# RWKV-7 recurrence in an encoder layer: 64x64 products per head and chunk in place of block-diagonal 128x128 ones, two chunks per turn, token shift moved to the projection

### What is the reference?

```python
xs = p + (p_prev - p) * mu                   # token shift; p = 1792 projected rows, p_prev one token earlier
r, k, v, xw, xa, xg = jnp.split(xs, ...)     # then decay w, gate a, kk from small matmuls
def step(S, inp):
    sa = jnp.einsum("bhvk,bhk->bhv", S, kk_t)
    S = (S * w_t[:, :, None, :]
         - sa[..., None] * (kk_t * a_t)[:, :, None, :]
         + v_t[..., None] * k_t[:, :, None, :])
    return S, jnp.einsum("bhvk,bhk->bhv", S, r_t)
```

### What does the change do?

The recurrence takes 128 tokens, two chunks, per turn, so there are 16 turns with 240 filling matmuls in each of the first 14. Every head's matrices are 64x64, the even head in partitions 0 to 63 and the odd head in 64 to 127, without zeros; each product of 128x128 becomes, for a pair of heads and a chunk, two matmuls of 64 rows, 64 columns and 64 moving columns, issued in turn to the upper-left and lower-right quadrant of the array. The steps that carry the state (`RH`, `R2`, `SA`, `O`, `S`) run once per chunk; all others once for both. Identity transposes become products with an identity. VectorE and ScalarE instructions now span 512 elements instead of 256 where they worked on tokens, and 512 as before where they worked on the padded matrices. The token shift leaves the turn: in the stage of the first 14 tiles ScalarE copies the block out of PSUM, VectorE subtracts and mixes it, and the SyncE queue stores it. A semaphore increment on TensorE (`waited`) stands behind each group of its waits.

```diff
@@ constants @@
 C = 64
-NCH = SEQ // C
+CH = 2
+T = CH * C
+NCH = SEQ // T
+FILL_AT = {"g": 70, "bon": 45, "KtT": 8, "BtT": 8, "L4": 7, "X3": 8, "yt": 7, "Y2": 7, "Y4T": 7,
+           ("RH", 0): 3, ("R2", 0): 3, ("SA", 0): 4, ("S", 0): 3, ("RH", 1): 4, ("R2", 1): 4, ("SA", 1): 4, ("S", 1): 48}
+HEADS = (slice(0, 64), slice(64, 128))
@@ Projection @@
+    def mix(self, dve, raw, rt):
...
+            dve.wait_ge(self.stored[u % 2], 8 * NB * (rt - par) + 16 * (u // 2) + 16)
+            self.out_s.wait(dve, b, rt + 2)
...
+                ins = dve.tensor_tensor(out[:, 1:BW], now[:, 0:BW - 1], now[:, 1:BW], ALU.subtract)
...
+            self.mix_s.done(dve.scalar_tensor_tensor(out=out, in0=out, scalar=mu, in1=now, op0=ALU.mult, op1=ALU.add), ("mixed", b))
@@ Rwkv @@
-        self.praw = sb("rows_in", [P, RT, C + 1])
-        self.xs = sb("rows_mixed", [P, RT, C])
-        self.KR = sb("kap_rho_wide", [P, NP, 2, P])
+        self.xs = sb("rows_mixed", [P, RT, T])
+        self.KR = sb("kap_rho", [P, 2, NP, T])
...
+    def waited(self, pe):
+        pe.sem_inc(self.pe_go, 1)
@@ vector_chunk becomes vector_turn @@
-        for h, rows in ((0, lo), (1, hi)):
-            tt(self.KB[rows, 0, :, rows], self.t[rows], self.Wi[rows], ALU.mult, f"kh{h}")
+        tt(self.KB[:, 0], self.t, self.Wi, ALU.mult, "kh")
...
-        tt(R[0][:, :, :], both[0][:, :, 0, :], bcm(k.m_lt8[:, :], NP), ALU.mult, "Nd")
+        tt(split(R[0]), self.both[0][:, :, 0, :], bcm(k.m_lt8[:, 0:C], MASKED), ALU.mult, "Nd")
@@ tensor_chunk becomes tensor_turn @@
-        def wide(bank, lhs, rhs, name):
+        def each(cs=range(chunks)):
             for j in range(NP):
-                mm = pe.matmul(self.bank[bank][:, j * P:(j + 1) * P], lhs[:, j, :], rhs[:, j, :], start=True, stop=True)
-            p.done(mm, name)
+                for c in cs:
+                    for h in HEADS:
+                        yield j, slice(c * C, (c + 1) * C), h
+        def done(mm, step):
+            p.done(mm, step)
+            fill(fill_at(step))
+        def product(bank, lhs, rhs, step):
+            for j, t, h in each():
+                mm = pe.matmul(self.bank[bank][h, j, t], lhs[h, j, t], rhs[h, j, t], start=True, stop=True)
+            done(mm, step)
+        def turned(bank, x, step):
+            for j, t, h in each():
+                mm = pe.matmul(self.bank[bank][h, j, t], x[h, j, t], k.ii[h, :], start=True, stop=True)
+            done(mm, step)
+        def grams(pair, x, step):
+            for j, t, h in each():
+                mm = pe.matmul(self.both[pair][h, j * CH + t.start // C], x[h, j, t], self.KR[h, :, j, t], start=True, stop=True)
+            done(mm, step)
+        def chunk(bank, c, terms, step):
             for j in range(NP):
                 for n, (lhs, rhs) in enumerate(terms):
-                    mm = pe.matmul(self.bank[bank][:, j * C:(j + 1) * C], lhs[:, j, :], rhs[:, j, :],
-                                   start=(n == 0), stop=(n == len(terms) - 1))
-            p.done(mm, name)
+                    for h in HEADS:
+                        t = slice(c * C, (c + 1) * C)
+                        mm = pe.matmul(self.bank[bank][h, j, t], lhs[h, j, t], rhs[h, j, :] if rhs is self.S else rhs[h, j, t],
+                                       start=(n == 0), stop=(n == len(terms) - 1))
+            done(mm, step)
...
         v.wait(pe, "L2", turn)
         g.wait(pe, "X1", turn)
-        wide(3, R[4], R[5], "X2")
+        self.waited(pe)
+        product(3, R[4], R[5], "X2")
...
+        for c in range(CH):
...
+            v.wait(pe, ("S", c - 1), turn) if c else v.wait(pe, ("S", CH - 1), turn - 1)
+            self.waited(pe)
+            chunk(1, c, [(self.KR[:, 0], self.S), (self.Lk, self.Vp)], ("RH", c))
...
+            chunk(4, c, [(self.KR[:, 1], self.S), (self.Mb, self.SA), (self.Mk, self.Vp)], ("O", c))
+            chunk(5, c, [(self.KB[:, 0], self.Vp), (self.KB[:, 1], self.SA)], ("S", c))
```

More of the change, by code:

```diff
@@ L11 @@
+import itertools
 from contextlib import ExitStack
@@ L84, in wait, with skip @@
         eng.wait_ge(self.sem, (turn - self.base) * self.per + self.place[step])
+    def skip(self, eng, step, turn):
+        at = self.place[step]
+        assert at == self.last % self.per + 1, (step, at, self.last)
+        self.last += 1
+        eng.wait_ge(self.sem, (turn - self.base) * self.per + at - 1)
+        eng.sem_inc(self.sem, 1)
     def open(self, eng):
@@ L111, in build_constants @@
         crows = ctx.enter_context(nc.sbuf_tensor("c_rows", [NCROW, P], F32))
+        k.ones, k.last, k.stat = k.pair[:, 0:C], k.m_le[:, C:C + 2 * RT].rearrange("p (r w) -> p r w", w=2), k.m_lt[:, C:C + 4 * NP * CH // 2]
+        pair = ctx.enter_context(nc.sbuf_tensor("pair_halves", [P, P], F32))
+        wide = {n: ctx.enter_context(nc.sbuf_tensor(f"wide_{n}", [P, P], F32)) for n in ("lt", "le", "lt8", "gt8", "gto")}
         ps = ctx.enter_context(nc.psum_tensor("vec_ps", [P, 512], F32))
@@ L162, in _ @@
-                step(pool.memset(k.m_lt8[:, :], 1.0))
+                step(pool.memset(k.pair[:, 0:C], 1.0))
+                step(pool.memset(pair[:, :], 0.0))
+                step(pool.memset(pair[0:64, 0:64], 1.0))
+                step(pool.memset(pair[64:128, 64:128], 1.0))
+                for name, base in (("lt", 0), ("le", 1)):
+                    step(pool.tensor_copy(wide[name][:, :], pair[:, :]))
+                    select(wide[name][:, :], [[1, P]], base, -1, ALU.is_gt, 0.0)
+                eight = wide["lt8"][:, :].rearrange("p (a b) -> p a b", b=8)
@@ L172, in _ @@
+                for name, m in (("lt", k.m_lt), ("le", k.m_le), ("lt8", k.m_lt8), ("gt8", k.m_gt8), ("gto", k.m_gto)):
+                    for half in (slice(0, 64), slice(64, 128)):
+                        step(pool.tensor_copy(m[half, 0:C], wide[name][half, half]))
                 step(pool.memset(k.restart[:, :], 1.0))
@@ L493, in __init__ @@
         self.out_s = Steps(ctx, nc, "proj_evacuated", [0, 1, 2, 3, 4])
+        self.mix_s = Steps(ctx, nc, "rows_shift_mixed", [(s, b) for b in range(NB) for s in ("diff", "mixed")])
         self.w = k.w_in.rearrange("(k p) n -> p k n", p=P)
@@ L555, in _ @@
                     pj.load(sp, 2 * i + par + 3)
+                    for b in range(NB):
+                        pj.store_rows(sp, 2 * i + par + 2, par, b)
+            pj.wait_stored(sp, RT)
         @block.scalar
@@ L567, in _ @@
                     for b in range(NB):
-                        pj.evacuate(act, 2 * i + par + 2, par, b)
-            pj.wait_stored(act, RT)
+                        pj.keep_rows(act, raw, 2 * i + par + 2, par, b)
+        @block.vector
+        def _(dve):
+            pj.mix_s.open(dve)
+            for rt in range(RT):
+                pj.mix(dve, raw, rt)
         @block.gpsimd
@@ L630, in __init__ @@
[L630 to L634, removed]
+        self.xs = sb("rows_mixed", [P, RT, T])
+        self.z = sb("decay_and_a", [P, 2 * NP, T])
+        self.W = sb("decays", [P, NP * CH, C + 1])
@@ L646, in __init__ @@
+        self.Wnow, self.Wbefore = self.W[:, :, 1:C + 1], self.W[:, :, 0:C]
+        self.bv = self.W[:, :, 0:C]
         self.two = [ctx.enter_context(nc.psum_tensor(f"wkv_two{j}", [P, 1024], F32)) for j in range(2)]
         one = [ctx.enter_context(nc.psum_tensor(f"wkv_ps{j}", [P, 512], F32)) for j in range(2)]
-        self.bank = [self.two[j // 2][:, (j % 2) * 512:(j % 2 + 1) * 512] for j in range(4)] + [t[:, :] for t in one]
+        banks = [self.two[j // 2][:, (j % 2) * 512:(j % 2 + 1) * 512] for j in range(4)] + [t[:, :] for t in one]
@@ L649, in __init__ @@
+        self.raw_bank = banks
+        self.bank = [b[:, 0:NP * T].rearrange("p (a t) -> p a t", t=T) for b in banks]
+        self.both = [t[:, 0:NP * T * 2].rearrange("p (a w t) -> p a w t", w=2, t=C) for t in self.two]
         self.rows_loaded = ctx.enter_context(nc.semaphore("rows_loaded"))
@@ L695, in pool_front @@
[L695 to L698, removed]
-    def scalar_front(self, act, turn):
[L702 to L708, removed]
+        f.done(pool.tensor_tensor(self.kk[:, :, :], self.xs[:, 4:8, :], self.cv("k_k", 4), ALU.mult), "kk")
@@ new lines, in pool_front, with f @@
+        f.wait(pool, "kk", turn)
+        self.pe_s.wait(pool, "Y4T", turn - 1)
+        self.act_s.wait(pool, ("RH", CH - 1), turn - 1)
+        self.pe_s.wait(pool, ("R2", CH - 1), turn - 1)
+        f.done(pool.tensor_tensor(self.sq, self.kk[:, :, :], self.kk[:, :, :], ALU.mult), "sq")
+    def scalar_front(self, act, turn):
+        def f(out, func, name, **kw):
+            self.act_f.done(act.activation(out, out, func, **kw), name)
+        act.wait_ge(self.rows_loaded, 16 * turn)
+        f(self.xs[0:64, 12, :], ACT.Tanh, "tanh")
+        f(self.xs[:, 13, :], ACT.Tanh, "tsg", scale=0.5)
@@ L710, in vector_front, with chunk_of, vector_turn @@
     def vector_front(self, dve, turn):
         self.act_f.wait(dve, "tsg", turn)
```

(251 more changed lines are left out.)

387 lines of the change are left out of this document (171 added, 216 removed).

### What did one profiled run look like?

One profiled execution on the slowest core, in us unless ns is written; L12 is line 12 of the kernel. 1 busy time (PEld: TensorE's weight loads), 2 busy tenths in 40 slices (PEclk: granted clock), 3 DMA queues, 4 the chain that ended last, 5 costly groups with the idle time before them and its releaser, 6 DMA issues. The chain is left out here.

```text
span 4758.7 us, 68342 instructions
## 1 busy us (share of the span) xinstructions
PE 4318.3 (91%) x25740; PEld 4009.9 (84%) x25740; DVE 1994.2 (42%) x3595; ACT 1438.1 (30%) x2483; POOL 574.4 (12%) x547
## 2 busy tenths in 40 slices
PE   6799899999999999986549979979999999999998
PEld 2499889999999999976436679969999999999997
DVE  3400144444444444444328843335344354353442
ACT  2311122222222222221116632124334343343432
POOL 1211222222222232222100000000000000000000
PEclk9899999999999999997659989989999999999999
DMA  7522111111111111100050053333434334343342
GB/s 223 160 74 69 46 39 48 38 37 38 38 38 46 40 37 38 37 23 11 7 162 21 17 168 105 118 94 107 134 107 140 111 111 130 107 137 111 110 128 79
DMA packets 595652, 390.72 MB, mean 82 GB/s; under 512 B 99312, under 2 KB 585352, under 8 KB 594448
## 3 DMA queue, kind: packets, MB, share of 16 engines
q1 hardware_dynamic: 537312, 313.89, 23.1%
q10 hardware_dynamic: 58160, 74.37, 4.4%
HBM read 306.86 MB, written 81.34 MB: 82 GB/s over the span
## 5 line engine op out<-in xcount | busy, mean ns | idle before, releaser
L522 PE MATMUL proj_ps<-h_hi,w_hi 128*128 128x416 f32 x1680 | 601.2, 358 | 14.0 <-POOL w_lo L507 14.0
L522 PE MATMUL proj_ps<-h_hi,w_lo 128*128 128x416 f32 x1680 | 611.4, 364 | 0.0
L522 PE MATMUL proj_ps<-h_lo,w_hi 128*128 128x416 f32 x1680 | 603.2, 359 | 0.0
L1950 DVE TENSOR_TENSOR ff_lo<-ff_raw,ff_hi 128x1024 fp32r<-128x1024 f32 x320 | 391.5, 1224 | 450.0 <-ACT ff_hi L1946 449.2
L1551 PE MATMUL ff_ps<-h_hi,ff_hi 128*128 128x416 f32 x1280 | 464.1, 363 | 25.2 <-DVE ff_lo L1950 23.9
L1946 ACT ACTIVATE ff_hi<-ff_raw 128x1024 fp32r<-128x1024 f32 x320 | 337.8, 1056 | 454.0 <-PE ff_ps L1551 432.7
L1551 PE MATMUL ff_ps<-hidden_hi,ff_hi 128*128 128x416 f32 x1280 | 459.6, 359 | 3.6 <-DVE ff_lo L1950 3.6
L1551 PE MATMUL ff_ps<-h_lo,ff_hi 128*128 128x416 f32 x1280 | 449.6, 351 | 5.4 <-issue 5.4
L1551 PE MATMUL ff_ps<-h_hi,ff_lo 128*128 128x416 f32 x1280 | 453.6, 354 | 0.0
L1551 PE MATMUL ff_ps<-hidden_hi,ff_lo 128*128 128x416 f32 x1280 | 451.4, 353 | 0.0
L1551 PE MATMUL ff_ps<-hidden_lo,ff_hi 128*128 128x416 f32 x1280 | 447.3, 349 | 0.0
(11 more groups left out here) (286 smaller groups left out, 7180.9 us busy)
## 6 DMA issues: line engine op xcount, KB each, us to landing
ff_raw<-in_w_ff SPq DMA_DIRECT2D x320, 512.0 KB, 3.9
keep_proj<-proj_out ACTq DMA_DIRECT2D x210, 208.0 KB, 1.9
ada_w<-in_w_ada SPq DMA_DIRECT2D x24, 1024.0 KB, 5.9
w_raw<-in_w_in SPq DMA_DIRECT2D x42, 512.0 KB, 4.2
gates<-keep_proj SPq DMA_DIRECT2D x80, 208.0 KB, 2.5
rows_in<-keep_proj SPq DMA_DIRECT2D x32, 448.0 KB, 5.3
x_then_x<-keep_xT SPq DMA_DIRECT2D x40, 208.0 KB, 2.4
keep_x2T<-x_then_x ACTq DMA_DIRECT2D x40, 208.0 KB, 1.9
```

Of the source, the lines that this page charges most:

```text
L522: mm = pe.matmul(self.ps[u][:, 0:BW], w[:, par, kk, :], a[:, kk, cols], start=(kk == 0 and j == 0), stop=(kk == KD - 1 and j == 2))
L1950: w.lo_s.done(dve.tensor_tensor(w.wlo[:, s % 2], w.raw[:, s % 4], w.whi[:, s % 2].bitcast(F32), ALU.subtract), s)
```

### What were the times without the change?

| | before |
|---|---|
| median of 3 runs | 4763.4 us (4760.57 to 4764.78) |
| profiled execution: its time, its span | 4760.88 us, 4758.7 us |
| TensorE matmul busy | 4318.3 us, 91% |
| VectorE busy | 1994.2 us, 42% |
| ScalarE busy | 1438.1 us, 30% |
| GpSimd busy | 574.4 us, 12% |
| stretch 960 to 1500 us (turns with fill): TensorE, VectorE busy | 520.52 us, 242.79 us |
| granted TensorE clock there | 0.99 |
| stretch 2250 to 2400 us (turns without fill): TensorE, VectorE busy | 91.64 us, 49.21 us |
| granted TensorE clock there | 0.69 |

### Faster or slower?

Change in run time: -4.3%.

The changed kernel took 4556.31 us (median; 4555.73 to 4565.98) where the kernel before took 4764.09 us beside it: a ratio of 0.9569, 95% interval 0.9553 to 0.9586, 208 us less. The profiled execution of the changed kernel was the slowest of its four, so the two profiled spans in the table lie 194 us apart.

What follows compares the result with a forecast made beforehand. The prediction took TensorE to set the pace of filled turns. Savings of 325 us there and 82 us in unfilled turns, less 10 us for the sample turn, made about 400 us: 4400 us, range 4310 to 4620 us.

Steps and rivals of the forecast that it cites:

- Recurrence on TensorE: 35 us a turn of 128 tokens from an overlap read off attention: TensorE's 928 recurrence instructions a turn: 33 ns each if opposite quadrants overlap like attention's column halves; 35 us with wider ones.
- A filled turn of 87 us, with an estimated 6 us of waits and restarts, 325 us saved in 14 turns: Filled turns: recurrence, 45.6 us of filling and 6 us of waits make 87 us where two took 110; 325 us saved.
- the wait term: Filled turns: an estimated 6 us of waits and restarts within the 87 us a turn.
- A turn of 106 us if the quadrants do not overlap: Filled turns: with partial quadrant overlap or weights loading one after the other (53 ns), 106 us; about 60 us saved.
- Unfilled turns: 82 us saved, less 10 us for the turn of the sample tokens: Turns without filling, chains of dependent steps: 75 us for two chunks, 232 - 150 = 82 us saved, less 10 us.
- The stage of the first 14 tiles stays as it is: Stage of the first 14 tiles: it stays with TensorE, and the mixing fits beside it; no saving counted.
- Slower if a small instruction kept 66 ns: TensorE recurrence: 66 ns whatever the size gives 65 us, a turn 117 us, time about 4790 us; slower had 0.05.

### Why the prediction held, and where its sum failed

The main cause of the gain is that TensorE works on two opposite quadrants at once. Products of 64x64 issued in turn to the two quadrants take 29.8 ns an instruction, where a 128x128 one took 106 ns. With the same matmuls sorted so that one quadrant's all come first they take 58 ns (50 to 54 ns averaged over a step), a filled turn takes 124.0 us instead of 104.0, an unfilled one 122.7 instead of 68.3, and the kernel 4965 us instead of 4556, 201 us slower than before the change. Summed from start to start over the trace's matmuls, without idle time and without the switches to and from the filling, the recurrence holds TensorE for 55.3 us per 128 tokens of a filled stretch before, 55.0 us sorted and 34.5 us in turn (granted clock 0.99, 0.92 and 0.90). So the smaller matrices alone bring TensorE next to nothing; the order in which they are issued does it. The Trainium skill says in TensorEngine Tiling (Array Packing), Key Properties, that different tiles can load weights and multiply in parallel; this trace agrees, 29 against 58 ns, on condition that neighbours in the instruction stream go to different tiles.

The main cause of the shortfall, 4556 us against the 4400 forecast, is the order of ScalarE's program: with two of its copies and one square moved forward in each filled turn the kernel took 4343.6 us. The forecast was faster, by about 400 us, and the range (4310 to 4620 us) held; point by point:

- **Recurrence on TensorE: 35 us a turn of 128 tokens from an overlap read off attention.** Right: 928 instructions a turn, as counted, and 34.5 us. The reading of attention was a little off: it divided the duration of 20 instructions, 1.31 us, by 20, but from their start to the next group's it is 1.24 us, so they cost 62 ns apiece and not 66, and half of that, 31 ns, is closer still to the 29.8 measured. That opposite quadrants would overlap like column halves was an assumption, and it held.
- **A filled turn of 87 us, with an estimated 6 us of waits and restarts, 325 us saved in 14 turns.** This is the term that was mis-sized. A filled turn took 104.0 us, so 14 x (110.4 - 104.0) = 90 us came of it. TensorE's idle times of over 0.15 us add up to 15.7 us a filled turn, and the lower clock behind them costs some 4 us more (the same matmuls against those of the kernel with both orders changed). Two waits, of 7.3 and 5.3 us, make up most of it. Both are places where an instruction on the path stands in ScalarE's queue behind one that is not: the copies that free the filling's PSUM banks behind copies that wait for VectorE, and the square that normalization needs behind the copy of the last filling block. Moving the first block copies forward gave 129 us back, the square 70 us, both together 213 us: 4343.6 us, 88.2 us a turn, almost the turn that was forecast. The step that failed was to take the wait term as one estimate: the table of filling amounts was read for TensorE alone, and not against the two PSUM banks and the place where ScalarE empties them. Another 2.8 us of idle time stand before the first step of the next turn, and 1.9 us of these go with the edge of the program's loop: behind turns that are written out the same step waits 0.83 us.
- **A turn of 106 us if the quadrants do not overlap.** The measured 104.0 us is near it, but by another path: the quadrants do overlap, and the waits took the rest.
- **Unfilled turns: 82 us saved, less 10 us for the turn of the sample tokens.** 97 us: two take 136.6 us (1993.40 to 2129.96) where four took 233.1 (2088.51 to 2321.62). From its predecessor's last step to its own, the turn of the sample tokens took 83.8 us before and 81.6 after, 2 us less and not 10 more. So the better outcome here hides a part of the miss in the filled turns; 90, 97 and 2 us make up 189 of the 194 us between the two profiled executions.
- **The stage of the first 14 tiles stays as it is.** Its matmuls ran from 206.47 to 525.81 us before, 319.3 us, and from 208.23 to 528.54 after, 320.3 us; VectorE's mixing fits beside them.
- **Slower if a small instruction kept 66 ns.** It did not; but the run sorted by quadrants, at 58 ns, shows how near that was.
- **Two chunks per turn.** With one chunk per turn the kernel took 4576.9 us, 21 us more. In the unfilled turns the second chunk saves 31 us (167.5 against 136.6 us). In the filled turns that run also places its filling differently, so the share of the two chunks there is not shown. Nor was the moved token shift tried by itself; what the traces show is that GpSimd's busy time fell from 574.4 to 310.3 us, and that TensorE set the pace of the filled turns before.

### What carries over to other kernels?

When small products go to different tiles of the array, order the loop so that neighbours change the tile; sorted the other way the same work was 9% slower as a whole kernel (4965 against 4556 us). When independent work is used as filling, follow its whole loop, banks and the engine that empties them included: a filling amount larger than the banks hold is a wait for whatever stands ahead of the emptying copy in that engine's program. A wait costs more than its length where the engine's clock falls behind it: 16 matmuls behind a wait of 7.29 us started 0.35 us apart instead of 0.19, 2.6 us more.

### What did the runs show of the hardware?

The gain of overlap is decided by issue order, over a short distance: in the run sorted by quadrants the second quadrant's instructions followed directly on the first's, and yet starts came closer than 58 ns only at the seam between the two halves (eight starts from 1502.00 to 1502.23 us). With 128 moving columns a 64x64 instruction took 109 ns there away from the seam, and 54 ns with the quadrants in turn. On the full array fewer moving columns saved little: from 960 to 1500 us before, an instruction of 128x128 took 118 ns with 128 moving columns and 113 ns with 64 (medians over the steps). After an idle time of 7.29 us the filling matmuls started 0.35 us apart for 16 instructions, at a granted clock of 0.50, then 0.19 again; in the stretch from 700 to 1700 us the granted clock was 0.90 with the two waits and 0.98 without.
